# A block triangular inverse: 16 by 16 blocks solved on VectorE, one per partition, in place of the first doubling levels; expert weights loaded in halves

## The diff under test

The inverses start from blocks of 16. SyncE stores the 128 diagonal 16 by 16 blocks of a pair to DRAM in 16 transfers of 64-byte pieces (eight per direction) and loads them back as one block per partition. VectorE solves them by 15 steps of forward elimination, two operations a step; the result goes to DRAM in one transfer and back onto the diagonals of a cleared tile in eight transfers of 64-byte pieces. VectorE turns the blocks (its transposition works within squares of 32). Levels 4, 5 and 6 remain, level 5's turning is done on VectorE too, and level 6's on TensorE. The second direction's matrices are kept turned, so that both directions use one mask. The next pair's projections, low-rank product, key norms and part of its decay stand ahead of level 4. In the experts, gate and up weights of one half of the input rows share a slot, each half has a semaphore of its own, and the halves are loaded as soon as the products on the old half are done.

```diff
--- before.py
+++ after.py
-        w_gu = [sem("w_gate_up_even"), sem("w_gate_up_odd")]
+        w_gu = [[sem("w_first_half_even"), sem("w_second_half_even")], [sem("w_first_half_odd"), sem("w_second_half_odd")]]
...
-        GATE_SLOT, UP_SLOT, DOWN_SLOT = (2, 1), (4, 3), (5, 0)
+        HALF_SLOT, DOWN_SLOT = ((2, 4), (1, 3)), (5, 0)
 
         def moe_weights(eng, n, v, first):
 
@@ -658,12 +658,16 @@
                 if p > 0:
                     at = TAB * n + TAB_CUM + N_STREAM * v + p - 1
                     upto = eng.value_load(JOBS[0:1, at:at + 1], min_val=1, max_val=4 * MAX_IT)
-                    eng.wait_ge(moe_ev["gated"], upto)
-                    if v == 1:
-                        eng.tensor_tensor(SS[:, 61:62], ident[:, 0:1], ident[:, 0:1], ALU.mult)
-                        eng.drain()
-                for s, w in ((GATE_SLOT[v], moe_w_gate), (UP_SLOT[v], moe_w_up)):
-                    eng.dma_start(slots[:, s, :, :], w[n, e].rearrange("(k p) n -> p k n", p=P)).then_inc(w_gu[v], 16)
+                for half, read in enumerate((moe_ev["half_gated"], moe_ev["gated"])):
+                    if p > 0:
+                        eng.wait_ge(read, upto)
+                        if v == 1:
+                            eng.tensor_tensor(SS[:, 61:62], ident[:, 0:1], ident[:, 0:1], ALU.mult)
+                            eng.drain()
+                    for at_k, w in ((0, moe_w_gate), (4, moe_w_up)):
+                        eng.dma_start(slots[:, HALF_SLOT[v][half], at_k:at_k + 4, :],
+                                      w[n, e, 512 * half:512 * half + 512, :].rearrange("(k p) n -> p k n", p=P)
+                                      ).then_inc(w_gu[v][half], 16)
...
-            def gate_up(v):
-                for k in range(KD):
-                    x = mHGT[v][:, (k % 4) * P + SUB * (k // 4):(k % 4) * P + SUB * (k // 4) + SUB]
-                    for f in range(2):
-                        mm = pe.matmul(PS[SUB * f:SUB * f + SUB, 2 + v, :].rearrange("p (a n) -> p a n", a=2), x,
-                                       slots[:, GATE_SLOT[v]:UP_SLOT[v] + 1:2, k, 256 * f:256 * f + 256],
-                                       start=(k == 0), stop=(k == KD - 1))
-                mm.then_inc(ev["gated"], 1)
+            def gate_up(v, loaded):
+                for half in range(2):
+                    pe.wait_ge(w_gu[v][half], loaded)
+                    for k in range(4 * half, 4 * half + 4):
+                        x = mHGT[v][:, (k % 4) * P + SUB * half:(k % 4) * P + SUB * half + SUB]
+                        for f in range(2):
+                            mm = pe.matmul(PS[SUB * f:SUB * f + SUB, 2 + v, :].rearrange("p (a n) -> p a n", a=2), x,
+                                           slots[:, HALF_SLOT[v][half], k % 4:8:4, 256 * f:256 * f + 256],
+                                           start=(k == 0), stop=(k == KD - 1))
+                    mm.then_inc(ev["half_gated"] if half == 0 else ev["gated"], 1)
...
+        BLK = 16
+        FIRST_LEVEL = LEVELS.index(BLK)
+        oBM, oBY = split(ZD, [BLK * BLK, BLK * BLK])
+        BM, BY = [b.rearrange("p (i j) -> p i j", j=BLK) for b in (oBM, oBY)]
+        blk_low = nc.dram_tensor("blk_low", (P, BLK * BLK), F32, kind="Internal").ap()
+        blk_inv = nc.dram_tensor("blk_inv", (P, BLK * BLK), F32, kind="Internal").ap()
+        BLK_IN, BLK_READ, BLK_OUT, BLK_BACK = 256, 272, 288, 416
...
-        def turn_x0_pe(pe, i, p):
-
-            pe.wait_ge(rw["xt0"] if p % 2 == 0 else rw["xt0_odd"], 2 * i + p // 2 + 1)
-            if p >= 2:
-                pe.wait_ge(rw["x0"], 4 * i + p - 1)
-            for c in range(4):
-                mm = pe.transpose(PS[:, 4 * (p % 2) + 2, c * P:c * P + P], XT_[:, p // 2, p % 2, c, :], ident)
-            mm.then_inc(rw["x0_turned"], 1)
-
         def level_left_pe(pe, i, n, p):
 
-            lv = 4 * (6 * i + n - 1)
-            if n == 1:
+            lv = 4 * (N_LEFT * i + n - FIRST_LEVEL)
+            if n == FIRST_LEVEL:
                 pe.wait_ge(rw["x0"], 4 * i + p + 1)
             else:
                 pe.wait_ge(rw["x"], lv - 4 + p + 1)
@@ -1583,28 +1586,32 @@
                 mm = pe.matmul(PS[:, p, c * P:c * P + P], LTS[p][:, c, :], XX[p][:, c, :], start=True, stop=True)
             mm.then_inc(rw["t1"], 1)
 
-        def level_turn_pe(pe, i, n, p):
-
-            pe.wait_ge(rw["x"], 4 * (6 * i + n - 2) + p + 1)
+        def level_turn_pe(pe, i, p):
+
+            pe.wait_ge(rw["x"], 4 * (N_LEFT * i + N_LEFT - 2) + p + 1)
             for c in range(4):
                 mm = pe.transpose(PS[:, 4 + p, c * P:c * P + P], XX[p][:, c, :], ident)
             mm.then_inc(rw["xt_turned"], 1)
 
         def level_right_pe(pe, i, n, p):
 
-            pe.wait_ge(rw["t1s"], 4 * (6 * i + n - 1) + p + 1)
-            if n > 1:
-                pe.wait_ge(rw["xt"], 4 * (5 * i + n - 2) + p + 1)
+            pe.wait_ge(rw["t1s"], 4 * (N_LEFT * i + n - FIRST_LEVEL) + p + 1)
+            if n > FIRST_LEVEL:
+                pe.wait_ge(rw["xt"], 4 * ((N_LEFT - 1) * i + n - FIRST_LEVEL - 1) + p + 1)
             for c in range(4):
                 xt = XT_[:, p // 2, p % 2, c, :]
-                l, r = (xt, T1[p][:, c, :]) if n < NL - 1 else (T1[p][:, c, :], xt)
+                l, r = (T1[p][:, c, :], xt) if n == NL - 1 and p >= 2 else (xt, T1[p][:, c, :])
...
@@ -1657,42 +1664,30 @@
             pe.wait_ge(rw["gram_read"], 4 * i + 2)
             gram_pe(pe, i, 1)
             ada_late_turn_pe(pe, i)
-            pe.wait_ge(ada_stored, i + N_EARLY + 1)
-            turn_x0_pe(pe, i, 0)
-            if i > 0:
-                pe.wait_ge(rw["rstd"], i)
-            for p in range(1, 4):
-                turn_x0_pe(pe, i, p)
+            if ahead:
+                if i > 0:
+                    pe.wait_ge(rw["rstd"], i)
+                pe.wait_ge(w_ready[0], (i + 1) * 48 + ODD_BASE[0] + 48)
+                proj_pe(pe, 1)
             pe.wait_ge(rw["lt"], 4 * i + 4)
             pe.wait_ge(rw["gram_read"], 4 * i + 4)
-            for p in range(4):
-                level_left_pe(pe, i, 1, p)
-            if ahead:
-                pe.wait_ge(w_ready[0], (i + 1) * 48 + ODD_BASE[0] + 48)
-                proj_pe(pe, 1)
-            for p in range(4):
-                level_right_pe(pe, i, 1, p)
             if ahead:
                 proj_pe(pe, 2)
                 proj_pe(pe, 0)
-            for n in range(2, NL):
-                turn_late = ahead and n in (3, 4)
+                pe.wait_ge(rw["zp"], 3 * (i + 1) + 3)
+                lora_pe(pe, i + 1, 0)
+                pe.wait_ge(rw["tanh_w"], i + 2)
+                kksum_pe(pe, i + 1)
+            pe.wait_ge(ada_stored, i + N_EARLY + 1)
+            for n in range(FIRST_LEVEL, NL):
                 for p in range(4):
                     level_left_pe(pe, i, n, p)
-                    if n == 2 and ahead and p < 3:
-                        pe.wait_ge(rw["zp"], 3 * (i + 1) + p + 1)
-                    if not turn_late:
-                        level_turn_pe(pe, i, n, p)
-                if turn_late:
-                    pe.wait_ge(rw["tanh_w"] if n == 3 else rw["kkrs"], i + 2)
-                    for p in range(4):
-                        level_turn_pe(pe, i, n, p)
+                    if n == NL - 1:
+                        if p == 0 and ahead:
+                            pe.wait_ge(rw["kkrs"], i + 2)
+                        level_turn_pe(pe, i, p)
                 for p in range(4):
                     level_right_pe(pe, i, n, p)
-                if ahead and n == 2:
-                    lora_pe(pe, i + 1, 0)
-                if ahead and n == 3:
-                    kksum_pe(pe, i + 1)
             if ahead:
                 lora_pe(pe, i + 1, 1)
             recurrence_pe(pe, i, ahead)
...
@@ -1772,22 +1767,15 @@
             gram_act(act, i, 0)
             ada_late_act(act, i)
             gram_act(act, i, 1)
-            for p in range(4):
-                act.wait_ge(rw["x0_turned"], 4 * i + p + 1)
-                act.activation(XX[p], PS[:, 4 * (p % 2) + 2, :].rearrange("p (c n) -> p c n", c=4),
-                               ACT.Copy).then_inc(rw["x0"], 1)
             if ahead:
                 for x in (1, 2, 0):
                     proj_act(act, i + 1, x)
-            for n in range(2, NL):
-                if ahead and n == 3:
-                    tanh_act(act, i + 1, 0)
-                if ahead and n == 4:
-                    kkrs_act(act, i + 1)
-                for p in range(4):
-                    act.wait_ge(rw["xt_turned"], 4 * (5 * i + n - 2) + p + 1)
-                    act.activation(XT_[:, p // 2, p % 2], PS[:, 4 + p, :].rearrange("p (c n) -> p c n", c=4),
-                                   ACT.Copy).then_inc(rw["xt"], 1)
+                tanh_act(act, i + 1, 0)
+                kkrs_act(act, i + 1)
+            for p in range(4):
+                act.wait_ge(rw["xt_turned"], 4 * i + p + 1)
```

(178 more changed lines are left out.)

26 lines of the change are left out of this document (13 added, 13 removed).

## The program it belongs to

```python
def rwkv_scan(decay, k, v, kk, a, s0, r=None):
    """S_t = S_{t-1} (diag(w_t) - kk_t^T (kk_t * a_t)) + v_t^T k_t ; y_t = S_t r_t."""
    ...
    def step(S, inp):
        w_t, k_t, v_t, kk_t, a_t = inp[:5]
        S = (S * w_t[:, :, None, :]
             - jnp.einsum('bhvk,bhk->bhv', S, kk_t)[..., None] * (kk_t * a_t)[:, :, None, :]
             + v_t[..., None] * k_t[:, :, None, :])
        y = jnp.einsum('bhvk,bhk->bhv', S, inp[5]) if emit else None
        return S, y
    ...

def routed_moe(h, router_w, router_b, w_gate, w_up, w_down):
    ...   # two of 16 experts per token, all in one group of four
    for e in range(N_EXPERTS):
        he = (jax.nn.silu(h @ w_gate[e]) * (h @ w_up[e])) @ w_down[e]
        out = out + gates[..., e:e + 1] * he
    return out.astype(h.dtype)
```

## Baseline

| | us |
|---|---|
| median of 3 runs | 2094.23 (2093.36 to 2098.98) |
| profiled execution, its own time | 2086.99 |
| span of its profile | 2085.0 |
| TensorE busy | 1671.9 (80%) |
| VectorE busy | 696.5 (33%) |
| left products of the levels (L1583), 6 pairs | 144.8 |
| right products (L1601), 6 pairs | 134.5 |
| turnings in the levels (L1590), 6 pairs | 67.1 |
| projections of the pairs (L1459), 6 pairs | 105.5 |
| gate and up products of the experts (L688), both layers | 322.0 |
| down products (L698), both layers | 148.8 |

### One profiled run, no edit

The page is one execution under the profiler, slowest core; times in us unless marked ns, Lnnn a source line. Parts: engine busy times, 40 slices in busy tenths (PEclk is TensorE's granted clock), DMA queues, the critical chain, the costliest instruction groups (busy, mean ns, idle before and its releaser), DMA issues.

```text
span 2085.0 us, 25842 instructions
## 1 busy us (share of the span) xinstructions
PE 1671.9 (80%) x10494; PEld 1085.9 (52%) x10495; DVE 696.5 (33%) x1261; ACT 440.9 (21%) x842; POOL 326.7 (16%) x306
## 2 busy tenths in 40 slices
PE   5699899798577777764799999999999886685574
PEld 2257777555332322223478797979798742232121
DVE  0013526422211111114556565656476322110012
ACT  1023323412000000002324242434344210000000
POOL 0002002002110000022341414141413011010001
PEclk8689899897698998887999999999999877888787
DMA  9997002033396699563220202020102054989983
GB/s 375 389 310 197 1 0 83 1 121 121 133 365 235 238 354 345 201 213 103 76 70 5 71 5 71 1 75 1 45 1 82 31 210 161 355 316 347 352 325 130
DMA packets 178635, 339.65 MB, mean 163 GB/s; under 512 B 11504, under 2 KB 69104, under 8 KB 178416
## 3 DMA queue, kind: packets, MB, share of 16 engines
q1 hardware_dynamic: 135664, 202.02, 28.2%
q0 software_dynamic: 28800, 113.25, 15.0%
q10 hardware_dynamic: 14080, 23.08, 3.6%
HBM read 306.87 MB, written 31.46 MB: 162 GB/s over the span
## 4 chain that ended last, share of the span: by engine, by line
PE 46%; issue 28%; DVE 8%; DMA 8%; ACT 4%; POOL 2%; DVEq 2%; POOLq 1%; ACTq 0%; PEldq 0%; SPq 0%; PEld 0%
PE PS L1583 6%; PE PS L1601 6%; DMA slots<-in_ada_w_dram 5%; PE PS L1459 5%; PE PS L395 4%; PE PS L880 3%; PE PS L1590 3%; DMA slots<-in_moe_w_up_dram 2%; PE PS L688 1%; PE PS L866 1%; PE PS L1624 1%; POOL slots L666 1%; PE PS L698 1%; PE PS L445 1%; PE PS L1365 1%
## 5 line engine op out<-in xcount | busy, mean ns | idle before, releaser
L688 PE MATMUL PS<-slots,SCR 128*64 128x512 f32 x1344 | 322.0, 636 | 165.2 <-DMA slots<-in_moe_w_up_dram 165.2
L688 PEld LDWEIGHTS PS<-slots,SCR 128*64 128x64 f32 x1344 | 109.8, 147 | 373.1 <-issue 192.4
L775 DVE SCALAR_TENSOR_TENSOR SCR<-SCR,PS 128x256 f32<-128x256 f32 x42 | 17.7, 421 | 459.1 <-ACT SCR L747 459.1
L747 ACT ACTIVATE SCR<-PS 128x256 f32<-128x256 f32 x42 | 16.1, 384 | 639.9 <-PE PS L688 639.9
L698 PE MATMUL PS<-slots,SCR 128*64 128x512 f32 x672 | 148.8, 594 | 0.7
L1583 PE MATMUL PS<-slots 128*128 128x128 f32 x1152 | 144.8, 275 | 0.0
L1583 PEld LDWEIGHTS PS<-slots 128*128 128x128 f32 x1152 | 137.0, 192 | 6.4 <-DVE slots L2020 3.8
L1601 PE MATMUL PS<-slots 128*128 128x128 f32 x1152 | 134.5, 275 | 0.0
L2013 DVE TENSOR_TENSOR slots<-PS,CST 128x512 f32<-128x512 f32 x144 | 99.0, 691 | 103.6 <-PE PS L1583 101.9
L1601 PEld LDWEIGHTS PS<-slots 128*128 128x128 f32 x1152 | 131.9, 192 | 2.4 <-issue 2.4
L2020 DVE TENSOR_TENSOR slots<-slots,PS 128x512 f32<-128x512 f32 x144 | 98.4, 688 | 68.2 <-PE PS L1601 67.3
(11 more groups left out here) (369 smaller groups left out, 2488.2 us busy)
## 6 DMA issues: line engine op xcount, KB each, us to landing
slots<-in_ada_w_dram SPq DMA_DIRECT2D x24, 2048.0 KB, 19.7
slots<-in_moe_w_gate_dram SPq DMA_DIRECT2D x16, 2048.0 KB, 13.7
slots<-in_moe_w_up_dram SPq DMA_DIRECT2D x16, 2048.0 KB, 22.1
slots<-in_moe_w_down_dram SPq DMA_DIRECT2D x16, 2048.0 KB, 17.3
slots<-in_moe_w_gate_dram POOLq DMA_DIRECT2D x16, 2048.0 KB, 14.5
slots<-in_moe_w_up_dram POOLq DMA_DIRECT2D x16, 2048.0 KB, 24.2
slots<-in_moe_w_down_dram POOLq DMA_DIRECT2D x16, 2048.0 KB, 12.8
hg<-SCR SPq DMA_DIRECT2D x25, 512.0 KB, 6.7
```

Of the source, the lines that this page charges most:

```text
L688: mm = pe.matmul(PS[SUB * f:SUB * f + SUB, 2 + v, :].rearrange("p (a n) -> p a n", a=2), x, slots[:, GATE_SLOT[v]:UP_SLOT[v] + 1:2, k, 256 ...
```

## Expected

The prediction took TensorE to bound the RWKV stage (busy 104 of 107 us a pair). Five pairs gave 70 us, the last 5 and the experts 20: 95 us less, so 1999 us, range 1950 to 2055.

## Measured

The edit saved 6.4% of the run time.

The changed kernel takes 1959.6 us (median of 4 runs, 1951.62 to 1971.6) against 2093.89 us of the kernel before: a ratio of 0.9358, 95% interval 0.9307 to 0.9409, or 134 us less. The kernel before has one run more here than in the table ahead, which gives 2094.23. The changed kernel's profiled execution has a span of 1956.0 us, 129 us less than before.

What follows compares the result with a forecast made beforehand.

Steps and rivals of the forecast that it cites:

- the two terms that were taken off for VectorE and for the clock: First level left: 8 us a pair for VectorE's turnings and decay sums; 18 us gain cut to 14 for lower clocks.
- 32 us from its path: TensorE, RWKV pair: removed levels 17.9 and 7.1 us, turning ahead with waits 3.5, two turnings of 1.75 moved to VectorE.
- a gain of 14 us a pair: RWKV stage: about 18 us per pair, cut to 14 for the clock; five pairs with a follower give 70 us.
- the outcome that it feared: Strided 64-byte transfers take 25 us each way, idling TensorE 35 us more per pair: 2170 us; slower given 0.07.
- The chain through DRAM: Blocks to VectorE and back: 24 us a pair, about 20 covered by the next pair's projections and products behind them.
- this chain of tanh, decay and mixed rows: RWKV pair: this chain ends only about 25 us after the gram products, so TensorE idles some 5 us.
- The gap: TensorE idles some 5 us in a pair, ahead of the first level left.
- The last pair: Last RWKV pair: nothing covers the chain, so it gains perhaps 5 us.
- The experts: Gate and up weights in halves: little idle left to fill in the second layer, 20 us gain over both layers.

## Looking back

### Why the change gained 134 us, and where the prediction's steps held

The prediction was 1999 us, 95 us less than before, with a range from 1950 to 2055. The kernel takes 1959.6, 134 us less. The direction was right, and so was where the gain comes from; the two terms that were taken off for VectorE and for the clock in the first level left were too large.

**The main cause: TensorE's work in the inverse.** The main cause of the 134 us is that TensorE, which bounds the RWKV stage, no longer makes the products and turnings of the first levels. The prediction said that TensorE bounds a pair of heads (104 of 107 us busy at a clock of 1.00) and that the change takes 32 us from its path. With this part of the change alone, the expert weights left whole, the kernel took 1976.8 us, a ratio of 0.9432 to the kernel before: 120 of some 141 us that the two parts gave when made alone. A pair went from 107.0 to 86.6 us. The balance of the third pair, read closely: 32.1 us taken out of TensorE's path by the distances between starts, 1.5 of them waits around the turning that is gone; 8.0 us of new waits (5.22 ahead of level 4, 1.37 and 0.47 at the low-rank and key norm products, 0.96 for VectorE at level 5); 3.0 us because the left products of level 4 ran at a granted clock of 0.53. That leaves 21.1, and 20.3 were measured. TensorE's busy time in the pair fell from 104.1 to 77.3 us.

**The step that was mis-sized: VectorE.** The prediction took 8 us a pair for the first level left, because VectorE has four turnings and the decay sums in it, and 4 more for a lower clock; it expected a gain of 14 us a pair. In the changed kernel TensorE waited 1.0 to 2.0 us for VectorE there, in the first five pairs, and the clock cost 1.4 to 3.0; the two together came to 3.4 to 4.0 us in each pair and not 12. Most of the miss is size: with unread products in the gap ahead of the level, so that the clock stayed at 1.00, the left products took 3.8 us instead of 6.76, and TensorE then waited 2.3 to 2.7 us for VectorE (four of those five pairs), a third of the 8. The rest is that the two terms are not independent, and the prediction added them as if they were. A slow left product gives VectorE time to keep up: in the changed kernel the stretch from level 4 to the recurrence took 28.7 to 28.8 us in all five pairs, whether the left products took 5.1 us or 6.8. A pair gained 20.4 us instead of 14; in five pairs that is 32 of the 39 us between the forecast gain and the measured one.

**Slips in the prediction's sums.** 32 less 5 less 8 is 19, and it took "about 18". For the outcome that it feared it counts 32 strided transfers a pair; the kernel has 24, 16 out and eight back. The 35 us that it gives for them would be 37 by its own figures (twice 25 less 5 and 8). Carried through, the first makes the forecast gain 5 us larger; the others touch only the feared outcome.

**The chain through DRAM.** The way of the blocks to VectorE and back was estimated at 24 us (5 out, 2.5 in, 6 to solve, 2.5 out, 8 back). By the trace it is at most 22.7: 4.8, 2.2, 8.4 and 1.8, and about 5.5 from the first issue back to the turning, as the last pair shows. The sum came close by luck, as two terms missed in opposite directions. The solution took longer, since its operations have up to 64 elements and took 0.17 to 0.23 us each, 0.28 with the gap between two; the estimate used a row of 3 elements with 0.16. The Trainium skill (VectorE: DVE Perf Modes, the section on the TRN2 errata) gives (N + 151) / 0.96 ns for a float32 addition of two tensors, as exact at 512 and 2048 elements. An estimate by it for 64 elements is 224 ns. The trace agrees, with 0.22 to 0.23 us for the multiplications and subtractions here. The transfers back were quicker than estimated.

**The feared outcome did not come.** The prediction's 2170 us needed 25 us for each way of the transfers of 64-byte pieces. They took 4.8 and about 5.5 us, and in five of six pairs that chain was not what TensorE waited for. GpSimd was: it mixed the next pair's rows in a buffer that the turning overwrites. With one of the two mixings moved to another buffer the kernel took 1945.9 us, 13.7 less than the changed kernel (17 by the ratios to the kernel before), the turning began right behind VectorE's decay sum, and a pair took 83.5 us in the mean. The prediction named this chain of tanh, decay and mixed rows and put its end about 25 us after the gram products; it came 26.7 us after them. That it ends in a buffer which the turning overwrites was not said there.

**The gap.** TensorE was to idle "some 5 us" in a pair ahead of the first level left. In the third pair it idled 5.22 us right ahead of level 4 and 1.84 in two smaller waits before, 7.1 in all; the first five pairs had 6.0 to 7.3.

**The last pair.** It was to gain 5 us. TensorE idles there for 22.2 us, since nothing covers the chain. From the end of the gram stage to the recurrence it takes 49.9 us instead of 56.4, 6.5 less.

**The experts.** Their weights loaded in halves were to give 20 us; with the halves alone the kernel took 2076.2 us, 20.8 less than the kernel before. The reason given, that little idle is left to fill where the DMA engines are busy, fits: the first layer's experts (DMA share 0.78 before) gave 17 us, the second's (0.89) about 1. No run varies the DMA share by itself, so this reason is argued and not shown.

**VectorE's turnings** between levels 4 and 5, with TensorE's and ScalarE's in their place, made no difference that these runs can tell: 86.5 us a pair instead of 86.6.

What stays open: the blocks alone gave 120 us by the medians, 12 more than the 108 that the traces of the kernel before and of the changed one assign to the RWKV stage. In the trace with the blocks alone that stage took 503.7 us against 507.6 in the changed kernel, which explains 4; the second layer's experts, with their weights loaded as before, took 4 us less than in the kernel before, for no reason that a run shows; and the profiled execution of the kernel before was 7 us faster than its median.

### What to carry to other kernels

When work is taken from the engine that bounds a stage and a longer chain through others is put in, lay the chain beside the work that can cover it, and ask for each link what else it waits for: here the DMA round trip of about 23 us was hidden but for the last pair, and a shared scratch buffer of GpSimd cost 14 to 17 us. Do not add a clock penalty and a wait for another engine in the same stretch; one hides part of the other, and each has to be sized from rows: VectorE's was a third of what was assumed. And products that fill a gap to hold the clock up are worth only what the next engine in line leaves, and cost what they run over the gap: here both came to about 7 us and the time stayed the same.

### What the runs showed of the hardware that was not expected

- After a gap of 5.2 us in TensorE (with 0.47 and 1.37 us of waits shortly before) the next 32 records took 6.76 us at a granted clock of 0.53, the lower of the two levels (1.2 of 2.4 GHz) for nearly all of them, and the ones after them 3.74 at 1.00. With the gap filled they took 3.80. The Trainium skill (TensorE: Matmul & The Clock Gate, Part 1) tells of these two levels, the lower after idle time and the higher after busy time, and the trace agrees.
- The length of the gap did not order the price. After gaps of 3.45 to 5.49 us the same 32 records took 5.14 to 6.76 us; after gaps of 2.03 to 2.46 us, in the kernel with the mixed rows in another buffer, 5.35 to 6.65, and the 6.65 came behind the shortest gap, 2.03 us. After 22.18 us of idle time they took 6.68.
- Six unread products of 512 columns took 5.15 us at a granted clock of 1.00, 0.86 each.
- A transfer of 128 or 256 pieces of 64 bytes landed 1.5 to 2.0 us after its issue, and eight of them went out in 3.76 us. The Trainium skill (DMA: Bandwidth & Descriptors, the section on the anatomy of one DMA) puts the fixed cost of a transfer issued by GpSimd at about 2.0 us, with most of it in the receipt of the write. The transfers of this chain, issued by SyncE and of up to 128 KB, lie close to it (1.5 to 2.1 us); how their time divides no run here shows.
- The turning of a 128 by 512 float32 tile took 0.67 us on VectorE, four of them 2.49 us.
